# A decoder step on one core: query tiles as three split products, and a shorter choice of keys

**Trace summary.** The page is one execution under the profiler, slowest core; times in us unless marked ns, Lnnn a source line. Parts: engine busy times, 40 slices in busy tenths (PEclk is TensorE's granted clock), DMA queues, the critical chain, the costliest instruction groups (busy, mean ns, idle before and its releaser), DMA issues.

```text
span 2637.8 us, 54662 instructions
## 1 busy us (share of the span) xinstructions
PE 2579.1 (98%) x19336; PEld 2280.9 (86%) x19336; DVE 1788.1 (68%) x3581; ACT 1311.9 (50%) x2640; POOL 257.2 (10%) x359
## 2 busy tenths in 40 slices
PE   8988899999999999999999999999999999999998
PEld 6777689999998887877799999978999999888786
DVE  4735569968897555553677777738996889655554
ACT  1344224457776444443455555522446777544443
POOL 0035100000000100000013333310000000100000
PEclk9999999999999999999999999999999999999999
DMA  5321044554445656557013333323555444565653
GB/s 174 119 72 36 16 144 161 178 174 153 160 153 176 223 188 213 188 183 252 21 30 92 92 92 90 93 93 124 172 175 166 160 153 160 194 208 188 215 190 121
DMA packets 112868, 382.08 MB, mean 145 GB/s; under 512 B 17465, under 2 KB 21818, under 8 KB 112130
## 3 DMA queue, kind: packets, MB, share of 16 engines
q1 hardware_dynamic: 94706, 324.40, 37.1%
q0 software_dynamic: 17936, 54.67, 6.8%
HBM read 373.94 MB, written 5.06 MB: 144 GB/s over the span
## 4 chain that ended last, share of the span: by engine, by line
PE 91%; DVE 5%; issue 1%; ACT 1%; DMA 0%; DVEq 0%; POOL 0%; SPq 0%; ACTq 0%; POOLq 0%
PE ps L827 90%; DVE arena L1632 2%; DVE ring_lo L1632 1%; ACT arena L2430 1%; DVE arena L1636 1%; DVE arena L1761 1%; PE ps L1171 0%; PE ps L893 0%; PE ps L1176 0%; ACT L2430 0%; DVE arena L1647 0%; DMA cst<-in_consts 0%; DVE xbuf L1632 0%; ACT w_hi L2430 0%; DVE arena L1650 0%
## 5 line engine op out<-in xcount | busy, mean ns | idle before, releaser
L1632 DVE TENSOR_TENSOR ring_lo<-ring,w_hi 128x1024 fp32r<-128x1024 f32 x512 | 625.8, 1225 | 413.8 <-ACT w_hi L2430 409.0
L2430 ACT ACTIVATE arena<-ps 128x256 f32<-128x256 f32 (+24 forms) x995 | 411.1, 431 | 750.4 <-PE ps L827 689.0
L2430 ACT ACTIVATE w_hi<-ring 128x1024 fp32r<-128x1024 f32 x512 | 542.4, 1059 | 364.3 <-PE ps L827 353.8
L827 PE MATMUL ps<-x_hi,w_hi 128*128 128x264 f32 x2048 | 592.0, 289 | 2.9 <-DVE ring_lo L1632 2.9
L827 PE MATMUL ps<-x_hi,ring_lo 128*128 128x264 f32 x2048 | 581.7, 284 | 0.0
L827 PE MATMUL ps<-x_lo,w_hi 128*128 128x264 f32 x2048 | 581.7, 284 | 0.0
L827 PE MATMUL ps<-w_hi,h_lo 128*128 128x512 f32 x1024 | 406.5, 397 | 0.0
L827 PE MATMUL ps<-w_hi,h_hi 128*128 128x512 f32 x1024 | 403.8, 394 | 1.1 <-issue 1.1
L827 PE MATMUL ps<-ring_lo,h_hi 128*128 128x512 f32 x1024 | 401.0, 392 | 0.0
L827 PEld LDWEIGHTS ps<-x_hi,w_hi 128*128 128x128 f32 x2048 | 386.3, 189 | 4.3 <-issue 4.3
L827 PEld LDWEIGHTS ps<-x_lo,w_hi 128*128 128x128 f32 x2048 | 386.2, 189 | 0.0
(11 more groups left out here) (176 smaller groups left out, 2551.7 us busy)
## 6 DMA issues: line engine op xcount, KB each, us to landing
ring<-in_wstream SPq DMA_DIRECT2D x608, 512.0 KB, 3.3
arena<-in_cache_t POOLq DMA_DIRECT2D x128, 128.0 KB, 2.3
arena<-in_cache_n POOLq DMA_DIRECT2D x128, 128.0 KB, 2.3
arena<-in_mla_w POOLq DMA_DIRECT2D x1, 3072.0 KB, 10.3
arena<-in_state POOLq DMA_DIRECT2D x4, 512.0 KB, 4.0
out_wkv_s<-arena POOLq DMA_DIRECT2D x4, 512.0 KB, 4.6
arena<-in_cache_t SPq DMA_DIRECT2D x128, 16.0 KB, 1.8
arena<-in_consts SPq DMA_DIRECT2D x1, 1536.0 KB
```

The source lines that it names most:

```text
L827: return nc.tensor.matmul(out, lhsT, rhs, start=start, stop=stop, **kw)
L1632: return v.tensor_tensor(out, a, b, op)
L2430: return nc.scalar.activation(out, in_, func, **kw)
```

**Starting point.**

| what | value |
|---|---|
| time, median of three runs (range) | 2642.7 us (2641.6 to 2644.8) |
| span of the profiled execution | 2637.8 us |
| busy over the span: PE, DVE, ACT, POOL | 98%, 68%, 50%, 10% |
| busy in 370 to 410 us, in the query tiles of layer 0: PE, DVE, ACT, POOL | 40.00, 38.79, 9.42, 0.00 us |
| one rounding of a tile on ScalarE (`w_hi<-ring`) | 1.059 us |
| one lower half on VectorE (`ring_lo<-ring,w_hi`) | 1.225 us |
| granted TensorE clock, mean of the core | 0.994 |

**Reference program.**

```python
def peer_ffn(x, w_q, sub_keys, u_tab, v_tab):          # 8 heads, 128 keys a half, top 16
    q = (xb @ w_q).reshape(PEER_BLOCK, PEER_HEADS, 2, PEER_D_KEY // 2)
    s = jnp.einsum('thcd,cnd->thcn', q, sub_keys).astype(F32)
    s1, i1 = lax.top_k(s[:, :, 0], PEER_TOPK)
    s2, i2 = lax.top_k(s[:, :, 1], PEER_TOPK)
    cand_s = (s1[..., :, None] + s2[..., None, :])      # 16 x 16 pairs
    cand_e = (i1[..., :, None] * PEER_N_KEYS + i2[..., None, :])
    top_s, top_pos = lax.top_k(cand_s, PEER_TOPK)
    experts = jnp.take_along_axis(cand_e, top_pos, axis=-1)
    gate = jax.nn.softmax(top_s, axis=-1)
    act = jax.nn.gelu(jnp.einsum('thkd,td->thk', u_tab[experts], xb).astype(F32))
    return jnp.einsum('thk,thkd->td', (gate * act).astype(xb.dtype), v_tab[experts])
```

**Modification.** Query tiles 0 and 1 of each layer stay plain f32 products. Tiles 2 to 15 are split as the expert tiles are: ScalarE rounds the upper half, up to three tiles ahead, GpSimd subtracts it to make the lower half in the ring slot, and TensorE multiplies 24 times instead of eight. The pairs of a head are cut from 256 to the 80 that can be among the best 16 (all 16 with the first key, a 7x8 block, 8 with the second side's first key), the place of a pair is worked out by `places`, and the one-hots, their products with the keys and the sums are made in fp16, the sums by folding halves. The exponentials move from hidden tile 28 to 21.

```diff
-EXP_AT = 28
+CAND = TOPK + 7 * 8 + 8
+WHOLE = 2
+EXP_AT = 21
...
+        query_upper = lambda g: upper_of(g + 2)
...
+            def query_lowers(layer):
+                for g in range(WHOLE, 16):
+                    n = TILES[f"wq{layer}"] + g
+                    w.next(qhi_ready)
+                    nc.gpsimd.tensor_tensor(lower_of(n), slot(n).rearrange("p c m -> p (c m)"),
+                                            query_upper(g).bitcast(F32), ALU.subtract).then_inc(qlo_ready, 1)
...
+            query_lowers(0)
             sample_experts(0)
...
+            query_lowers(1)
             sample_experts(1)
...
-                        for c in range(DC):
-                            if g == 0:
-                                w.next(xn_part)
-                            last = mm(ps[:, g % 2, 0:T], wt[:, c, :], xn[:, c, :], c == 0, c == DC - 1)
+                        if g < WHOLE:
+                            for c in range(DC):
+                                if g == 0:
+                                    w.next(xn_part)
+                                last = mm(ps[:, g % 2, 0:T], wt[:, c, :], xn[:, c, :], c == 0, c == DC - 1)
+                        else:
+                            if g == WHOLE:
+                                pe.wait_ge(xlo_ready, layer + 1)
+                            w.next(qlo_ready)
+                            split = (query_upper(g), lower_of(first + g))
+                            for c in range(DC):
+                                for k, (i, j) in enumerate(PASSES):
+                                    last = mm(ps[:, g % 2, 0:T], split[i][:, c * P:(c + 1) * P], x_half[j][:, c, :],
+                                              c + k == 0, c == DC - 1 and k == 2)
...
             def choose_head(h, pace):
-                shape = [P, TOPK, TOPK]
-                for i in range(2):
-                    last = tt(cand[:, i].rearrange("p (a b) -> p a b", a=TOPK),
-                              v16[:, i, 2 * h].unsqueeze(2).broadcast_to(shape),
-                              v16[:, i, 2 * h + 1].unsqueeze(1).broadcast_to(shape), ALU.add)
-                own(last)
-                pace(2 * 400)
+                first, second = v16[:, :, 2 * h], v16[:, :, 2 * h + 1]
+                own(pair_sums(cand, first, second, [P, 2]))
+                pace(400)
                 top16([(ts16[:, i, h], posu[:, i, h], cand[:, i], cand2[:, i]) for i in range(2)], pace)
...
+            def places(a, b, part):
+                own(v.scalar_tensor_tensor(part, a, 9.0, b, ALU.is_ge, ALU.mult))
+                own(tt(b, b, part, ALU.subtract))
+                own(v.scalar_tensor_tensor(part, a, -1.0, part, ALU.add, ALU.add))
+                v.tensor_scalar(a, a, 1.0, 8.0, ALU.is_equal, ALU.mult)
+                own(v.tensor_scalar(part, part, 0.0, None, ALU.max))
+                own(tt(b, b, a, ALU.add))
+                return v.tensor_copy(a, part)
...
                 for i in range(2):
-                    one_hot(i, 0)
-                    pace(2190)
-                    own(one_hot(i, 1))
-                    pace(2190)
-                    keys(i, 0)
-                    pace(2190)
-                    own(keys(i, 1))
-                    pace(2190)
-                    take(i, 0)
-                    pace(2190)
-                    own(take(i, 1))
-                    pace(2190)
+                    for k in range(2):
+                        table(i, k)
+                        last = one_hot(i, k)
+                        if k == 0:
+                            pace(1600)
+                    own(last)
+                    pace(1600)
+                    for k in range(2):
+                        last = keys(i, k)
+                        pace(1100)
+                    own(last)
+                    for n in (32, 16, 8):
+                        for k in range(2):
+                            last = fold(k, n)
+                        own(last)
+                        pace(30 * n)
+                    for k in range(2):
+                        last = chosen(i, k)
+                    own(last)
...
+                def query_half(g):
+                    n = first + g
+                    act.wait_ge(slot_in[n % RING], 16 * (n // RING + 1))
+                    fn(query_upper(g), slot(n).rearrange("p c m -> p (c m)")).then_inc(qhi_ready, 1)
+                for g in range(WHOLE, WHOLE + WHI):
+                    query_half(g)
                 for g in range(17):
                     if g < 16:
                         act.wait_ge(tile_used, first + g + 1)
+                        if WHOLE <= g < 16 - WHI:
+                            query_half(g + WHI)
                         fn(qs_all[:, g % 2, g // 2 * NS:(g // 2 + 1) * NS], ps[:, g % 2, NP_:T])
```

More of the change, by code:

```diff
@@ L371, in build @@
         i16u = A(2 * 16 * TOPK).bitcast(U32).rearrange("p (i g k) -> p i g k", i=2, g=16)
[L372 to L375, removed]
+        cand = A(2 * CAND, 2, CAND)
+        cand2 = A(2 * CAND, 2, CAND)
+        eqs = [A(PH * 128).bitcast(F16).rearrange("p (g n) -> p g n", n=64) for _ in range(2)]
+        tabs = [A(PH * 32).bitcast(F16).rearrange("p (h n u) -> p h n u", h=PH, u=4) for _ in range(2)]
+        abh = A(2 * P).bitcast(F16).rearrange("p (i k n) -> p i k n", i=2, k=2)
+        top_low = A(P)
         ts16 = A(2 * PH * TOPK, 2, PH, TOPK)
@@ L382, in build @@
         qb = [A(NP_), A(NP_)]
-        key_of = lambda i, k: i16f[:, i].rearrange("p (h two) k -> p h two k", two=2)[:, :, k, :
-                                                   ].unsqueeze(2).broadcast_to([P, PH, TOPK, TOPK])
-        eq_rows = lambda e: e.rearrange("p h (a b) -> p h a b", a=TOPK)
         assert top[0] <= FIXED, (top[0], FIXED)
@@ L395, in build @@
         i16sf = A(2 * TOPK, 2, TOPK)[0:SR]
-        cands = A(256)[0:SR]
-        cands2 = A(256)[0:SR]
+        cands = A(CAND)[0:SR]
+        cands2 = A(CAND)[0:SR]
+        lows = A(TOPK)[0:SR]
         eqss = [A(256, TOPK, TOPK)[0:SR] for _ in range(2)]
@@ L533, in build @@
         q_copied = sem("q_copied")
+        qhi_ready = sem("qhi_ready")
+        qlo_ready = sem("qlo_ready")
         s_copied = sem("s_copied")
@@ L946, in experts @@
                 parts = lambda e: (upper_of(e), lower_of(u0 + e))
-                pe.wait_ge(xlo_ready, layer + 1)
                 marks[layer] = list(taken)
@@ L1709, in top16, with pair_sums @@
                 pace(n)
+            def pair_sums(out, first, second, shape):
+                d = len(shape)
+                tt(out[..., 0:TOPK], first[..., 0:1].broadcast_to(shape + [TOPK]), second, ALU.add)
+                tt(out[..., TOPK:TOPK + 56].rearrange("p i (a b) -> p i a b" if d == 2 else "p (a b) -> p a b", b=8),
+                   first[..., 1:8].unsqueeze(d + 1).broadcast_to(shape + [7, 8]),
+                   second[..., 0:8].unsqueeze(d).broadcast_to(shape + [7, 8]), ALU.add)
+                return tt(out[..., TOPK + 56:CAND], first[..., 8:TOPK], second[..., 0:1].broadcast_to(shape + [8]), ALU.add)
             def choose_head(h, pace):
@@ L1726, in choose_samples @@
                 top16([(v16s[:, k], i16su[:, k], Ss[:, k], Ss2[:, k]) for k in range(2)], pace)
-                shape = [SR, TOPK, TOPK]
-                own(tt(cands.rearrange("p (a b) -> p a b", a=TOPK), v16s[:, 0].unsqueeze(2).broadcast_to(shape),
-                       v16s[:, 1].unsqueeze(1).broadcast_to(shape), ALU.add))
+                own(pair_sums(cands, v16s[:, 0], v16s[:, 1], [SR]))
                 pace(400)
                 top16([(ts16s, posus, cands, cands2)], pace)
+            def places(a, b, part):
[6 more added lines that the diff above has]
+                return v.tensor_copy(a, part)
             def gates(pace):
                 for i in range(2):
-                    v.tensor_copy(i16f[:, i], i16u[:, i])
                     best, pos = ts16[:, i], posu[:, i].rearrange("p h k -> p (h k)")
@@ L1739, in gates @@
                     tt(best, best, smax[:, i].broadcast_to([P, PH, TOPK]), ALU.subtract).then_inc(gate_in, 1)
-                    v.tensor_scalar(abu[:, i, 0, :], pos, 4, None, ALU.logical_shift_right)
-                    own(v.tensor_scalar(abu[:, i, 1, :], pos, 15, None, ALU.bitwise_and))
+                    v.tensor_scalar(abu[:, i, 0, :], pos, 3, None, ALU.logical_shift_right)
+                    own(v.tensor_scalar(abu[:, i, 1, :], pos, 7, None, ALU.bitwise_and))
                     own(v.tensor_copy(abf[:, i], abu[:, i]))
-                    pace(1200)
+                    own(places(abf[:, i, 0, :], abf[:, i, 1, :], top_low))
+                    v.tensor_copy(abh[:, i], abf[:, i])
+                    pace(1500)
                 v.tensor_copy(i16sf, i16su)
@@ L1746, in gates @@
                 tt(ts16s, ts16s, smaxs.broadcast_to([SR, TOPK]), ALU.subtract).then_inc(gate_in, 1)
-                v.tensor_scalar(abus[:, 0], posus, 4, None, ALU.logical_shift_right)
```

(39 more changed lines are left out.)

**After the run.** The edit hardly moved the run time (+0.45%).

The kernel became slower: 2654.8 us (median of 11 runs, 2649.7 to 2663.1) against 2644.4 us for the kernel before in the same series, ratio 1.0045 with a 95% interval of 1.0034 to 1.0057. The profiled execution spans 2651.2 us, 13.4 us more than before.

The account below looks back on a forecast made before the run. The prediction took TensorE to bound the query stage, with VectorE just behind. It summed 9.1 - 1 - 0.5 = 7.6 us a layer, 15 us in two, to forecast 2628 us, range 2621 to 2638 us.

Parts of the forecast that it names:

- The tiles' own gain: Query tiles on TensorE: a split tile repeats every 3.36 us, 0.65 us sooner; fourteen tiles give 9.1 us a layer.
- The start: Start of the query tiles: ScalarE rounds three tiles before its first copy, delaying that some 3.2 us, TensorE about 1 us.
- 80 candidates in place of 256 shorten each head, so it should keep up: VectorE's heads beside the query tiles: VectorE would become the limit at 3.36 us a tile, but shorter heads keep pace.
- VectorE's 97%: Query stage, 370 to 410 us: TensorE is busy throughout and bounds it, with VectorE at 97% just behind.
- So I count half a microsecond of loss: End of the gates: fp16 removes VectorE time, places and small operations outside the pacing add some; 0.5 us a layer lost.
- The strongest way to be slower: fp16 operations at one element a cycle: 13 us a layer escape pacing, TensorE starves 11 us, about 2649 us; slower 0.09.

**Why the prediction was wrong.**

The forecast was 2628 us, range 2621 to 2638 us; measured were 2654.8 us, against 2644.4 us for the kernel before.

The main cause is VectorE's work in the gates that the pacing, the count of columns by which VectorE puts lower halves in between its other work, counts too short or not at all, so that TensorE runs out of lower halves. With the counts raised to what the trace showed (and the exponentials four tiles later), and GpSimd's subtraction left as it is, the kernel took 2632.9 us, 21.9 us less and inside the range forecast, and no wait at the end of the gates was left. The later exponentials alone, without the counts, made it 2661.8 us, so the gain needs the counts; the counts without the later exponentials were not run. The shorter choice of keys without any split tile took 2658.5 us, as slow as the whole change.

The second cause is GpSimd's subtraction, which holds up VectorE's additions: with zeros written in its place, which reads nothing and leaves out the lower parts of the query products, and the pacing of the change, the kernel took 2642.9 us, 11.9 us less. With both edits it took 2619.4 us, 35.5 us less, which is about the sum of the two. The split without the shorter choice took 2652.8 us, with TensorE standing still for 11.3 us before the first hidden tile.

- **The tiles' own gain: right.** Forecast was a query tile every 3.36 us in place of 4.01 us; the trace shows 3.36 us. Fourteen tiles are 9.1 us a layer.
- **The start: right in its cause, a little short.** I took 1 us a layer; TensorE waits 0.8 us for the first copy and 0.8 us for the first subtraction, which itself took 3.51 us in place of 2.40 us; it began while VectorE's subtraction of the whole input (`x_lo`) was still running.
- **"80 candidates in place of 256 shorten each head, so it should keep up": this step failed first.** I read VectorE's 97% as being just behind. A head took 10.21 us before, two query tiles 8.02 us: VectorE fell 2.2 us further behind with each head and had its fifth head done only 1.7 us before the first hidden tile. TensorE could gain there only what VectorE gained. The shorter choice does bring a head to 8.09 us, but beside GpSimd's reading three heads take 9.5 to 10.1 us. TensorE waits 3.8 us before the first hidden tile, and runs at about half its clock for some 4 us afterwards; with zeros written in place of the subtraction this wait is gone, so the shorter heads would have kept up. That GpSimd could slow VectorE was not in my sum at all.
- **"So I count half a microsecond of loss" for places and small operations outside the pacing: the mis-sized term.** It cost 6.6 us of waits a layer: 2.5 us from 460 to 482 us, 3.7 us at 507 us, the rest between. The kernel before waited 1.4 us in its gates, so the loss is 5.2 us, ten times what I counted, and the clock after it comes on top. The diff had what was needed: `places` and the work around it, thirteen operations, in 1500 columns (3.3 us against the 1.5 us that they stand for), and 6.1 us of work with 720 counted columns from the second folds on, 2.1 times TensorE's 2.91 us a tile. The last 4.3 us of that, sums and samples, stood uncounted in the kernel before too and cost it only 0.6 us: an old gap became dear when the new work had used up the lower halves in store. The counts are a model of time, and I took them for durations.
- **The clock after a pause was left out.** Its price here is an estimate from the granted clock. From 412 to 416 us the granted clock was 0.55 and 0.60 in two slices of 2 us, which is 0.45 x 2 + 0.40 x 2 = 1.7 us of work lost; after the second pause, with 0.83 us, 2 us and 2 us of busy time at 0.50 and 2 us at 0.85, it is 0.4 + 1 + 1 + 0.3 = 2.7 us. Four pauses of 3.7 to 3.8 us in the two layers and the clock after them make 15 + 9 = 24 us of the profiled 2651.2 us. With what was measured in place of the forecast's terms, a layer comes to 9.1 - 1.6 - 3.8 - 1.7 - 5.2 - 2.7 = -5.9 us; it lost 7.1 and 7.7 us, so 1 to 2 us a layer are not accounted for.
- **The strongest way to be slower had the right path and the wrong reason.** It let the fp16 operations run at one element a cycle, so that work escapes the pacing and TensorE starves of lower halves. The starving came, but the fp16 one-hots of 2048 elements took 1.22 us against 2.28 us in f32; what escaped was other work. That its 2649 us came near the result is luck: its 13 us a layer are not worked out (eight operations 1.2 us too long are 9.6 us, and half of the eight are paced at 1600 columns, not 1100), and GpSimd's hold and the clock were not in it.

The Trainium skill, in the page "SBUF — State Buffer", section "Who interferes with whom", says that a VectorE instruction with two SBUF inputs contends with a GpSimd instruction that reads SBUF, and not with one that only writes it. This case's traces agree on both: 0.46 us of additions become 1.86 to 2.45 us beside a subtraction and stay 0.46 us inside a memset of GpSimd.

**What to carry to other kernels.**

Before pricing a faster engine, look for the engine next in line and measure its period on the same unit of work (here 10.2 us a head against 8.0 us for two tiles); a busy share of 97% doesn't say whether it keeps up or is falling behind. Work that is interleaved by a count of columns is right only while the count matches the time: after an operation is replaced, set the counts anew from the trace and look for the longest stretch without the work that the other engine waits for, old stretches included: one that cost 0.6 us before was part of a wait of 3.7 us after. When work moves to GpSimd, look at what VectorE does with two inputs at that time.

**What the runs showed of the hardware that I had not expected.**

- GpSimd's f32 subtraction over 1024 columns held the first of VectorE's three short additions until its own end (the three took 2.44 us in place of 0.46 us), while VectorE's searches for the greatest values, with one input, took the same 0.87 us for four beside it. The hold seems to go both ways: the first subtraction, begun while VectorE's two-input `x_lo` was running, took 3.51 us instead of 2.40 us; no run isolates this. A cast of VectorE with one input, 0.42 us before, took 2.57 us beside the subtractions and 0.87 us beside GpSimd's zeros, so for the cast writing alone was not free. Timeline of VectorE in the kernel after:

```profile
354.62 2.36 DVE L1656 TENSOR_TENSOR x_lo<-arena,x_hi 128x2112 fp32r<-128x2112 f32 x1 [2.17 <-ACT x_hi L2485]
356.90 2.57 DVE L1863 CAST arena<-cst 128x512 f16<-128x512 f32 x1
```

- After its pauses of 3.7 and 3.8 us TensorE's granted clock lay at 0.50 to 0.60, the lower of its two levels for most of that time, for some 4 to 6 us; beside the shorter waits near 475 us it stayed at 1.00, and so it did after a wait of 2.5 us at 517 us in the kernel whose exponentials alone were moved.
